# Key-side running sums of the forgetting heads from transposes of the broadcast sums, with their decay maps made in two halves

## The edit

The query-side sums are made ahead of the second half of `turn_qk`. The key-side sums are no longer products: `cq[:, tt, f]`, once VectorE has copied it to SBUF (`cq_kept`), is broadcast to 128 columns and transposed, two transposes a head. Four heads fit into the two banks (`ck_rows`), so four are made before the scores and four after the weight unit of step 0; VectorE makes the first four decay maps before the first masks, and the last four after the split of step 0.

```diff
+CK_FIRST = 4
...
+        def ck_rows(f):
+
+            return ps[:, 2 + f // 2 % 2, f % 2 * SEQ:(f % 2 + 1) * SEQ]
...
-                link(dve.tensor_copy(cq[:, :, :], ps[:, 4, 0:TT * N_FOX].rearrange("p (t n) -> p t n", t=TT)))
-                for f in range(N_FOX):
-                    dve.wait_ge(ck_done, N_FOX * l + f + 1)
-                    c = ps[:, 2 + f % 2, 0:SEQ]
+                dve.tensor_copy(cq[:, :, :], ps[:, 4, 0:TT * N_FOX].rearrange("p (t n) -> p t n", t=TT)).then_inc(cq_kept, 1)
+                dve.wait_ge(cq_kept, l + 1)
+
+                def make_decay(f):
+
+                    dve.wait_ge(ck_done, N_FOX * l + f // 2 * 2 + 2)
+                    c = ck_rows(f)
...
+                for f in range(CK_FIRST):
+                    make_decay(f)
                 for s in range(ITEMS + 2):
...
                     if s in SPLIT_STEPS:
                         split(n0 + 17 + SPLIT_STEPS.index(s))
+                    if s == 0:
+                        for f in range(CK_FIRST, N_FOX):
+                            make_decay(f)
...
                 unit(n0 + 14, 0, 0)
-                for g in range(4, 8):
-                    turn_qk(g)
                 pe.wait_ge(logf_ready, l + 1)
                 pe.wait_ge(pool_made, 5)
                 pe.wait_ge(acc_free, a0 + 6)
                 sums(4, fl[:, 1]).then_inc(cq_done, 1)
-                for f in range(N_FOX):
-                    if f >= 2:
-                        pe.wait_ge(ck_used, N_FOX * l + f - 1)
-                    o = ps[:, 2 + f % 2, 0:SEQ]
-                    f0, f1 = (fl[:, 1, tt, f:f + 1].to_broadcast([P, P]) for tt in range(TT))
-                    pe.matmul(o, f0, tri[:, :], start=True, stop=False)
-                    pe.matmul(o[:, P:SEQ], f1, tri[:, 0:P], start=False, stop=True).then_inc(ck_done, 1)
+                for g in range(4, 8):
+                    turn_qk(g)
+
+                def turn_ck(f):
+
+                    if f >= CK_FIRST:
+                        pe.wait_ge(ck_used, N_FOX * l + f // 2 * 2 - CK_FIRST + 2)
+                    for tt in range(TT):
+                        ins = pe.transpose(ck_rows(f)[:, tt * P:(tt + 1) * P], cq[:, tt, f:f + 1].to_broadcast([P, P]), ident[:, :])
+                    ins.then_inc(ck_done, 1)
+
+                pe.wait_ge(cq_kept, l + 1)
+                for f in range(CK_FIRST):
+                    turn_ck(f)
...
                     else:
-                        pe.wait_ge(ck_used, N_FOX * l + 1)
+                        pe.wait_ge(cq_kept, l + 1)
...
                     if i >= 2:
                         pe.wait_ge(pv_taken, ITEMS * l + i - 1)
+                    else:
+                        pe.wait_ge(ck_used, N_FOX * (l + 1))
...
                         unit(n0 + u, u % 2, 0)
+                    if s == 0:
+                        for f in range(CK_FIRST, N_FOX):
+                            turn_ck(f)
```

More of the change, by code:

```diff
@@ L216, in trunk @@
         cq_done, ck_done, ck_used = sem("cq_done"), sem("ck_done"), sem("ck_used")
+        cq_kept = sem("cq_kept")
         scored, masked, expd, weighed = sem("scored"), sem("masked"), sem("expd"), sem("weighed")
```

## The computation

```python
log_f = jax.nn.log_sigmoid((f_logit + fox_bias).astype(jnp.float32))
c = lax.cumsum(log_f, axis=1)                       # (1, 256, 8)
c_k = jnp.transpose(c, (0, 2, 1))[:, :, None, :]
...
sf = (jnp.einsum('bqhd,bkhd->bhqk', qbf, k_f) * ATTN_SCALE
      + jnp.transpose(cb, (0, 2, 1))[..., None] - c_k)
pf = jax.nn.softmax(jnp.where(causal, sf, -jnp.inf), axis=-1)
```

## The kernel as it stood

| | before |
|---|---|
| median of 3 runs | 1748.7 us (1746.08 to 1749.57) |
| profiled execution, own time | 1747.95 us |
| its span in the trace | 1746.2 us |
| TensorE busy | 1690.4 us, 97% |
| VectorE busy | 1295.7 us, 74% |
| ScalarE busy | 1085.7 us, 62% |
| chain that ended last | TensorE 91%, VectorE 4%, ScalarE 3% |
| mean granted TensorE clock | 0.993 |

### Its profile

How to read it: one execution, slowest core, us unless ns; L and a number is a source line. 1 busy time by engine, 2 the same in 40 slices (tenths; PEclk the granted TensorE clock), 3 DMA queues, 4 the chain that set the end, 5 groups by cost and what they waited for, 6 DMA issues and landing times.

```text
span 1746.2 us, 22397 instructions
## 1 busy us (share of the span) xinstructions
PE 1690.4 (97%) x8010; PEld 1388.6 (80%) x8010; DVE 1295.7 (74%) x1309; ACT 1085.7 (62%) x1039; POOL 5.1 (0%) x17
## 2 busy tenths in 40 slices
PE   6999999999999999799999999999999999999997
PEld 5877877888787787678888888888888788788785
DVE  6566655454656665588888888888888888888886
ACT  5356545434434664467677677677676777777674
POOL 0000000000000000000000000000000000000000
PEclk9999999999999999899999999999999999999999
DMA  8632425555553242389999999899899899999993
GB/s 294 231 114 73 169 96 169 193 193 171 195 195 113 97 153 89 121 317 373 353 334 374 338 354 374 317 365 369 329 365 375 323 363 357 325 378 353 344 364 135
DMA packets 204031, 460.45 MB, mean 264 GB/s; under 512 B 10513, under 2 KB 13265, under 8 KB 203985
## 3 DMA queue, kind: packets, MB, share of 16 engines
q1 hardware_dynamic: 202816, 456.69, 73.0%
q0 software_dynamic: 592, 2.10, 0.4%
q10 hardware_dynamic: 576, 1.05, 0.2%
HBM read 458.76 MB, written 1.05 MB: 263 GB/s over the span
## 4 chain that ended last, share of the span: by engine, by line
PE 91%; DVE 4%; ACT 3%; SPq 1%; issue 1%; DMA 0%; DVEq 0%; ACTq 0%
PE ps L1173 27%; PE ps L1175 27%; PE ps L1174 27%; PE ps L1493 2%; PE ps L1502 2%; PE ps L1526 1%; DVE w_lo L673 1%; ACT w_hi L396 1%; PE ps L1407 1%; PE ps L1203 1%; PE ps L1385 1%; PE ps L1303 1%; DMA kv<-mem 0%; PE ps L1316 0%; ACT x_hi L407 0%
## 5 line engine op out<-in xcount | busy, mean ns | idle before, releaser
L673 DVE TENSOR_TENSOR w_lo<-raw,w_hi 128x2048 fp32r<-128x2048 f32 x433 | 985.1, 2290 | 247.9 <-ACT w_hi L396 247.8
L396 ACT ACTIVATE w_hi<-raw 128x2048 fp32r<-128x2048 f32 x433 | 829.8, 1918 | 284.4 <-PE ps L1175 278.1
L1173 PE MATMUL ps<-w_hi,x_hi 128*128 128x512 f32 (+1 forms) x2048 | 803.7, 392 | 9.6 <-DVE w_lo L673 5.0
L1175 PE MATMUL ps<-w_hi,x_lo 128*128 128x512 f32 (+1 forms) x2048 | 795.5, 388 | 0.0
L1174 PE MATMUL ps<-w_lo,x_hi 128*128 128x512 f32 (+1 forms) x2048 | 794.6, 388 | 0.0
L1173 PEld LDWEIGHTS ps<-w_hi,x_hi 128*128 128x128 f32 x2048 | 385.2, 188 | 92.0 <-DVE w_lo L673 7.9
L1175 PEld LDWEIGHTS ps<-w_hi,x_lo 128*128 128x128 f32 x2048 | 385.0, 188 | 80.2
L1174 PEld LDWEIGHTS ps<-w_lo,x_hi 128*128 128x128 f32 x2048 | 385.4, 188 | 76.4
L407 ACT ACTIVATE x_hi<-ps,gain 128x256 fp32r<-128x256 f32 x96 | 37.4, 480 | 51.3 <-PE ps L1203 51.3
L628 ACT ACTIVATE x_hi<-ps 128x512 fp32r<-128x512 f32 x48 | 28.8, 599 | 59.5 <-PE ps L1526 59.5
L684 DVE SCALAR_TENSOR_TENSOR x_lo<-ps,gain,x_hi 128x256 fp32r<-128x256 f32 x96 | 39.5, 477 | 25.3 <-ACT x_hi L407 25.2
(11 more groups left out here) (235 smaller groups left out, 833.6 us busy)
## 6 DMA issues: line engine op xcount, KB each, us to landing
raw<-w_e SPq DMA_DIRECT2D x336, 1024.0 KB, 7.1
raw<-w_ff SPq DMA_DIRECT2D x33, 1024.0 KB, 5.0
raw<-w_in SPq DMA_DIRECT2D x24, 1024.0 KB, 5.7
raw<-w_mkv SPq DMA_DIRECT2D x16, 1024.0 KB, 5.1
raw<-w_out SPq DMA_DIRECT2D x8, 1024.0 KB, 5.1
raw<-w_mq SPq DMA_DIRECT2D x8, 1024.0 KB, 5.0
raw<-w_mo SPq DMA_DIRECT2D x8, 1024.0 KB, 5.6
h<-x SPq DMA_DIRECT2D x1, 1024.0 KB, 5.0
```

Source lines behind the costliest of these rows:

```text
L396: act.activation(w_hi[:, n % SPLIT, :], raw[:, n % RAW, :], ACT.Copy).then_inc(hi_split, 1)
L673: dve.tensor_tensor(w_lo[:, n % SPLIT, :], raw[:, n % RAW, :], w_hi[:, n % SPLIT, :].bitcast(F32), ALU.subtract).then_inc(lo_split, 1)
L1173: pe.matmul(o, xh, wh, start=first, stop=False, **kw)
L1175: return pe.matmul(o, xl, wh, start=False, stop=last, **kw)
```

## Measured

The edit saved 0.6% of the run time.

| | before | after |
|---|---|---|
| median | 1748.6 us (1746.1 to 1749.6, 5 runs) | 1739.1 us (1737.0 to 1740.4, 5 runs) |
| ratio | | 0.994, 95% interval 0.9929 to 0.9951 |
| profiled execution, own time | 1747.95 us | 1739.09 us |
| its span | 1746.2 us | 1737.4 us |
| mean granted TensorE clock | 0.993 | 0.991 |

The kernel became 9.5 us faster; the interval of the ratio makes that 8.6 to 12.4 us. The forecast was 1738.5 us, in 1735.5 to 1743.0 us.

A forecast was written before the change was run, and what follows sets the result against it. TensorE was taken as the bound: first scores about 5.9 us earlier, 5.0 us left after the late transposes, 5.1 us a layer with the eviction gap, 10.2 us for two, giving 1738.5 us, between 1735.5 and 1743.0.

The forecast's parts named there:

- TensorE bounds the kernel here: From first key-side product to first scores TensorE spends 6.83 us on eight heads; first scores would start about 5.9 us earlier.
- a transpose costs 0.11 us: Key-side sums: 0.11 us a transpose, two a head, 0.9 us for the first four heads and 0.9 us for the others.
- the copy of the query-side sums hides: Before the transposes: the copy they need hides behind the second half of the query and key turns.
- part of the late transposes falls into the wait of 0.66 us: At the next unit TensorE sat idle 0.66 us for the eviction; late transposes falling into that gap cost nothing.
- VectorE catches up with the late maps: Four late maps, 2.6 us, stand ahead of the first weighing; VectorE catches up before the steps without a unit.
- My way to the slower side: Late maps, weighing, masks and split, roughly 7.7 us, uncovered by units: loses 2.6 us a layer, 1754 us; chance of slower 0.04.
- nothing later takes this back: After the change's stretch: the weight stream has room, DMA share 0.37, and its buffers move with TensorE, so the gain stays.
- the sum: Both layers together: 5.1 us saved a layer, 10.2 us for two.

## Looking back

### Why the prediction was right in its sum, and where a step of it missed

The main cause of the gain is time of TensorE ahead of the first scores of each attention. Before, the key-side sums of eight heads held it for 6.8 us; now four heads hold it for 0.97 us, and four more cost 0.5 to 0.6 us net behind a weight unit. A head takes 0.24 us of transposes where it took 0.65 us of products, and TensorE no longer waits between heads for VectorE to free a bank. That is 5.3 us a layer in two pairs of traces, 10.6 us in all. The timed runs show 9.5 us (interval 8.6 to 12.4) and, in a second set on one chip, 10.3 us (1749.64 against 1739.36 us).

Point by point:

- That TensorE bounds the kernel here, and the scores wait for all eight heads: borne out. The first scores came 5.81 us earlier (forecast: 5.9), and all of it but the cost of the late half, 5.30 us, was still there at the fifth pair of scores, the last before the steps without a weight unit.
- That a transpose costs 0.11 us if a broadcast operand is as fast as another: borne out. Eight took 0.97 us, 0.12 us each. The rows call each one 272 ns long, but they overlap: they start every 0.12 us, and this interval is the price. The Trainium skill, "TensorE: Matmul & The Clock Gate", Part 4, PE-mode transpose, tells of about 275 ns for a bf16 one in a kernel's context; the length in the rows, for f32, is close to it (272 ns). An estimate for the sixteen of a layer by the page's 275 ns would be 4.4 us, where the trace has 1.9 us.
- That the copy of the query-side sums hides, since the sums move ahead of the turns: borne out. With the sums put back behind the turns, TensorE waited 0.34 us for the copy, and the layer lost 0.53 us.
- That part of the late transposes falls into the wait of 0.66 us for the eviction of keys and values: borne out, but put too low. With the late half left out a layer was only 0.58 us shorter, not 0.97, and the 0.66 us wait came back in place of 0.33 us. I had put down 0.1 us for this term, and it was 0.39 us by that run. Between the traces before and after, the stretch from the first to the fifth scores grew from 28.85 to 29.36 us, so the late half cost 0.51 us there: the lead of 5.81 us less that is the 5.3 us a layer, where I had 5.1.
- That VectorE catches up with the late maps: borne out. They held it until 123.8 us, and it waited for TensorE again from 133.7 us. With the maps left out too the stretch was shorter by no more than the transposes explain. My way to the slower side, 1754 us by that lag, did not happen.
- That nothing later takes this back: this step missed for one pair of traces and held for the other. In the first pair the kernel after was 12.2 us ahead at the fifth scores of layer 1 and 8.8 us at the end of the span. The losses lie where TensorE was granted less than full clock, which the sum had left out: 2.3 us between 601 and 656 us (clock 0.66 at 600 to 610 us, where the kernel before had 1.00), of which 0.6 us came back around 720 us, and 1.7 us between 1713 and 1724 us (0.87 against 1.00 for the same work). Before that the kernel before had lost 1.2 us by a spell of its own at 170 to 180 us (0.83). In the second pair the spans differ by 10.6 us, the full gain. Taking only runs with a mean clock of 0.991, four of the kernel before (second set) average 1749.7 us and six of the kernel after (both sets) 1739.0 us, 10.7 us apart.

That the time came within 0.6 us of the forecast of 1738.5 us is in part luck. The stretch gave 10.6 us where the sum had 10.2, and the clock, which the sum left out, differed among 18 runs of the kernel before (mean 0.995 to 0.988), whose times spread over 8 us.

What the diff does not say is how the two parts work together. With the halves but the old products the kernel took 1746.34 us, 7.0 us above the changed one (1739.36 us beside it): a head then costs 0.65 us in place of 0.24, and nothing hides that. With the transposes but all eight heads ahead of the scores it took 1746.16 us, 6.8 us above: VectorE then sets the pace, at 0.65 us a map, and TensorE waits for a bank for each head from the third on. In both the query-side sums stayed ahead of the turns. One without the other brings 1.8 or 1.95 us a layer at full clock, together 5.3. The 1.6 us beyond their sum fit two limits of equal pace, 0.65 us a head on either engine: lifting one leaves the other.

### What to carry to other kernels

When a producer and a consumer alternate over few buffers, compare their paces before making either cheaper: here 0.65 us a head on both engines meant that a cheaper product alone was worth little more than a third of what it was together with moving half of the maps behind work that covers them. Look at every wait that is there already: short work put into the wait for an eviction came at 0.58 us in place of 0.97. And price back-to-back TensorE instructions by the distance of their starts, not by their length in the rows.

### What the runs showed of the hardware

- A load of weights broadcast from one column (step zero) takes 137 ns (median of 32 in the trace after), an ordinary one for a transpose of queries or keys 140 ns (median of 64 in the trace before): the broadcast cost nothing extra here.
- A spell of lower clock is not only noise from one execution to the next. At the end of the two attentions, two traces each of the kernel before and after agree in place to ten microseconds (170 to 180 us before, 600 to 610 us after), and small edits move it: with the sums put back late it was gone from both places, and without the late half there was one in each layer (0.76 at 160 to 170 us, 0.66 at 600 to 610 us). All eight traces have further spells between 700 and 740 us and in the last 40 us. The mean clock goes with the time: among 18 runs of the kernel before, 0.995 came with 1745.99 us and 0.988 with 1754.33 us, about 1.2 us for each 0.001. That spread of 8 us is nearly the size of the change, so a difference of this size between two single executions says little before their clocks are compared.
